# Decoder layer on eight cores: side pieces of latent attention in an order of their own per engine and in free banks, and the second latent pass in blocks

## The edit

- The second half of the latent pass is no longer one loop over the contraction with four blocks in each step: each block is finished by itself (`latents(4)` to `latents(7)`). The scores of the first two pairs of stick heads stand between the blocks.
- The common list `SIDE_SLOTS` is replaced by one order for each engine. A piece goes to a bank out of `SIDE_BANK` (0, 2, 4, otherwise 7), and TensorE waits, at written places, for the reading of the piece that last used the bank.
- The squares and sums of the first four latent blocks move from ScalarE to VectorE, ahead of the first scan, and those of the last four from VectorE to ScalarE.
- GpSimd makes the rotary keys right after the latents' roots, and no longer splits a weight; the split goes to VectorE. Each power is waited for by its name.
- The gate weights get other places in SBUF, and their loads and those of the last early weights other times of issue. `g_row`, `qtok` and `low_sq2` move too.
- In latent attention the scores of head 3 come before the transposes of head 1's weights.

```diff
...
-GATE_PIECES = [(172, 176, 180, 184), (112, 124, 184, 140), (124, 140, 128, 144), (76, 80, 84, 88)]
+GATE_PIECES = [(172, 176, 180, 184), (124, 140, 128, 144), (132, 148, 112, 184), (124, 140, 128, 144)]
...
-SIDE_SLOTS = [[[("qup", 0)], [("qup", 1), ("ckT", 0)], [("ckT", 1), ("g", 0), ("gs", 0), ("ckT", 2), ("ckT", 3)]],
-              [[("kv", 0)], [("kv", 1)], [("kv", 2), ("g", 1), ("gs", 1), ("kv", 3)]],
-              [[("kv", 4)], [("kv", 5)], [("kv", 6), ("g", 2), ("gs", 2), ("kv", 7), ("qTn", 0)]],
-              [[("qTr", 0)], [("krT", 0)], [("krT", 1), ("g", 3), ("gs", 3)]]]
...
+PE_SIDES = [("qup", 0), ("ckT", 0), ("ckT", 1), ("g", 0), ("kv", 0), ("gs", 0), ("kv", 1), ("kv", 2), ("g", 1), ("qup", 1), ("ckT", 2), ("gs", 1), ("kv", 3), ("ckT", 3), ("g", 2), ("kv", 4), ("kv", 5), ("kv", 6), ("kv", 7), ("qTn", 0), ("gs", 2), ("krT", 0), ("g", 3), ("krT", 1), ("qTr", 0), ("gs", 3)]
+ACT_SIDES = [("qup", 0), ("ckT", 0), ("ckT", 1), ("g", 0), ("kv", 0), ("kv", 1), ("kv", 2), ("g", 1), ("qup", 1), ("ckT", 2), ("kv", 3), ("ckT", 3), ("g", 2), ("kv", 4), ("kv", 5), ("kv", 6), ("kv", 7), ("qTn", 0), ("krT", 0), ("g", 3), ("krT", 1), ("qTr", 0)]
+DVE_SIDES = [("ckT", 0), ("ckT", 1), ("gs", 0), ("gs", 1), ("ckT", 2), ("ckT", 3), ("gs", 2), ("qTn", 0), ("krT", 0), ("krT", 1), ("qTr", 0), ("gs", 3)]
+SQUARE_ORDER = [("kv", 0), ("kv", 1), ("kv", 2), ("qup", 0), ("qup", 1), ("kv", 3), ("kv", 4), ("kv", 5), ("kv", 6), ("kv", 7)]
+SIDE_BANK = {("ckT", 0): 4, ("ckT", 1): 0, ("kv", 0): 0, ("kv", 2): 0, ("qup", 1): 2, ("ckT", 2): 0, ("kv", 3): 2, ("kv", 4): 0, ("kv", 6): 0, ("qTn", 0): 2, ("gs", 2): 4, ("krT", 0): 0, ("krT", 1): 0, ("qTr", 0): 4}
 
...
-        for i in range(I_QUP + 1, N_EARLY):
-            load_early(i)
-        sp.wait_ge(sem["e_mm"], NT)
-        load_gate(1, (0,))
-        sp.wait_ge(sem["s_qk"], 1)
-        load_gate(1, (1, 3))
-        sp.wait_ge(sem["side_mm"], SIDE_AT["g", 0] + 1)
-        load_gate(1, (2,))
-        sp.wait_ge(sem["side_mm"], SIDE_AT["g", 1] + 1)
-        load_gate(2, (0, 1))
+        load_early(I_UK)
         sp.wait_ge(sem["s_qk"], 2)
-        load_gate(2, (2, 3))
-        sp.wait_ge(sem["side_mm"], SIDE_AT["kv", NT - 1] + 1)
+        load_gate(1, range(4))
+        load_early(I_UK + 1)
+        sp.wait_ge(sem["s_qk"], 3)
+        sp.wait_ge(sem["side_mm"], side_mm_count(("g", 0)))
+        load_gate(2, range(4))
+        load_early(I_UV)
+        sp.wait_ge(sem["side_mm"], side_mm_count(("g", 1)))
         load_gate(3, range(4))
...
-        inverse_root(LOW_ROW, NT)
-        inverse_root(LOW_ROW, NT, NT)
-
-        pool.wait_ge(sem["w_h"], I_UK + 1)
-        pool.wait_ge(sem["w_l"], I_UK)
-        s = EARLY_SLOT[I_UK]
-        G.tensor_tensor(WL[s][:, 0:width(I_UK)], raw[s][:, 0:width(I_UK)], WH[s][:, 0:width(I_UK)], ALU.subtract).then_inc(sem["w_l"], 1)
-        inverse_root(QN_ROW, MH)
...
+        inverse_root(LOW_ROW, NT)
+        inverse_root(LOW_ROW, NT, NT)
         rotary_key()
-
-        pool.wait_ge(sem["q_done"], 2)
-        G.memset(QR2[ROPE:P, :, :].bitcast(F32), 0.0).then_inc(sem["qr_zero"], 1)
-        pool.wait_ge(sem["qr_zero"], 1)
-
...
-        for u in range(2):
-            stick_omb(u)
-            stick_beta(u)
-        for m in range(4):
-            low_squares(m)
-        for m in range(4, NT):
-            act.wait_ge(sem["e_mm"], m + 1)
-            act.wait_ge(sem["low_copied"], m)
-            A(low[:, m, :], ps[:, LOW_BANK[m], 0:LOW], ACT.Copy).then_inc(sem["low_copied"], 1)
-        split(11)
...
-        for i in range(SBH // 2 - 1):
-            stick_omb(2 * i + 2)
-            stick_copy(2 * i)
-            sides(SIDE_SLOTS[i][0])
-            stick_beta(2 * i + 2)
-            stick_omb(2 * i + 3)
-            stick_copy(2 * i + 1)
-            sides(SIDE_SLOTS[i][1])
-            stick_beta(2 * i + 3)
-            if i == 0:
-                split(12)
-            sides(SIDE_SLOTS[i][2])
-            if i == 1:
-                split(13)
-        stick_copy(SBH - 2)
...
+        side("qup", 0)
+        stick_omb(0)
+        low_squares(4)
+        stick_beta(0)
+        stick_omb(1)
+        split(I_UK)
+        stick_beta(1)
+        low_squares(5)
+        low_squares(6)
+        stick_omb(2)
+        stick_omb(3)
+        stick_copy(0)
+        stick_beta(2)
+        low_copy(7)
+        side("ckT", 0)
+        side("ckT", 1)
+        side("g", 0)
+        low_squares(7)
+        stick_beta(3)
+        side("kv", 0)
+        stick_copy(1)
+        split(I_QUP + 2)
+        squares_of("kv", 0)
+        stick_omb(4)
+        stick_beta(4)
+        side("kv", 1)
+        stick_copy(2)
+        stick_omb(5)
...
-        stick_scan(0)
-        stick_product(0)
-        low_means(0)
-        stick_scan(1)
-        stick_product(1)
-        latents_normed(0)
-        low_squares()
-        split(11)
...
-        low_sums()
-        low_means(1)
-        for i in range(SBH // 2 - 1):
-            stick_scan(2 * i + 2)
-            sides(SIDE_SLOTS[i][0])
-            stick_product(2 * i + 2)
-            stick_scan(2 * i + 3)
-            if i == 0:
-                latent_query_means()
-            sides(SIDE_SLOTS[i][1])
-            stick_product(2 * i + 3)
-            if i == 0:
-                latents_normed(1)
-            elif i == 1:
-                latent_queries()
-            sides(SIDE_SLOTS[i][2])
-            if i == 1:
-                dve.wait_ge(sem["w_l"], I_UK + 1)
-                split(13)
...
+        for m in range(4):
+            low_out(m)
+        low_squares()
+        low_sums()
+        low_means(0)
+        low_out(4)
+        stick_scan(0)
+        low_out(5)
+        latents_normed(0)
+        stick_product(0)
+        low_out(6)
+        stick_scan(1)
+        stick_product(1)
+        split(I_UK)
+        stick_scan(2)
+        stick_product(2)
+        side("ckT", 0)
+        side("ckT", 1)
+        low_means(1)
+        stick_scan(3)
+        stick_product(3)
+        side("gs", 0)
+        latents_normed(1)
+        split(I_QUP + 2)
+        stick_scan(4)
+        stick_product(4)
+        key_sums(0)
+        stick_scan(5)
+        stick_product(5)
+        key_sums(1)
+        side("gs", 1)
+        side("ckT", 2)
+        key_sums(2)
+        latent_query_means()
+        key_sums(3)
+        side("ckT", 3)
+        latent_queries()
+        stick_scan(6)
+        stick_product(6)
+        stick_scan(7)
+        key_sums(4)
+        stick_product(7)
+        key_sums(5)
...
-        for hf in range(2):
+        for kt in range(KD):
...
+            pe.wait_ge(sem["w_l"], I_E + kt // 4 + 1)
+            wh, wl = hl(I_E + kt // 4, (4, LOW))
+            for m in range(4):
+                if kt == 0:
+                    values_out(LOW_BANK[m])
+                last = three(ps[:, LOW_BANK[m], 0:LOW], [h[:, 0, kt, m * P:(m + 1) * P] for h in (hH, hL)], (wh[:, kt % 4, :], wl[:, kt % 4, :]), kt == 0, kt == KD - 1)
+                if kt == KD - 1:
+                    last.then_inc(sem["e_mm"], 1)
+
+        def latents(m):
+
+            if m == 6:
+                pe.wait_ge(sem["qp_l"], 1)
+            elif m < 6:
+                pe.wait_ge(sem["low_copied"], m - 3)
             for kt in range(KD):
...
-                for m in range(4 * hf, 4 * hf + 4):
-                    if kt == 0:
...
-                    last = three(ps[:, LOW_BANK[m], 0:LOW], [h[:, m // 4, kt, m % 4 * P:(m % 4 + 1) * P] for h in (hH, hL)], (wh[:, kt % 4, :], wl[:, kt % 4, :]), kt == 0, kt == KD - 1)
-                    if kt == KD - 1:
-                        last.then_inc(sem["e_mm"], 1)
-                if hf and kt == 3:
-                    last.then_inc(sem["pe_chunk"], 1)
-                if hf and kt == 2:
-                    pe.wait_ge(sem["cq_copied"], 1)
-                    stick_scores(0)
+                last = three(ps[:, LOW_BANK[m], 0:LOW], [h[:, 1, kt, (m - 4) * P:(m - 3) * P] for h in (hH, hL)], (wh[:, kt % 4, :], wl[:, kt % 4, :]), kt == 0, kt == KD - 1)
+            last.then_inc(sem["e_mm"], 1)
+
+        def evacuated(what, g):
+
+            if what in ("ckT", "qTn", "qTr", "krT", "gs"):
+                pe.wait_ge(sem["side_v"], side_v_count((what, g)))
+            else:
+                pe.wait_ge(sem["side_a"], side_a_count((what, g)))
 
...
-            n = SIDE_AT[what, g]
-            if n:
-                pe.wait_ge(sem["side_a"], side_a_count(SIDE[n - 1]))
-                pe.wait_ge(sem["side_v"], side_v_count(SIDE[n - 1]))
-            else:
-                pe.wait_ge(sem["low_copied"], NT)
+            b = side_bank((what, g))
             if what == "krT":
                 pe.wait_ge(sem["kr_done"], 2)
                 for t in range(4):
-                    last = turn(ps[:, 7, t * P:(t + 1) * P], krr[:, 4 * g + t, :, :].rearrange("p e n -> p (e n)"))
+                    last = turn(ps[:, b, t * P:(t + 1) * P], krr[:, 4 * g + t, :, :].rearrange("p e n -> p (e n)"))
```

(260 more changed lines are left out.)

224 lines of the change are left out of this document (100 added, 124 removed).

## What the kernel has to compute

```python
shift1, scale1, gate1, shift2, scale2, gate2 = split(silu(c) @ w_ada + b_ada)
h = rms_norm(x, norm_attn) * (1 + scale1) + shift1
q_sb, k_sb, v_sb, c_q, c_kv, k_rope = split(h @ w_in)      # 512, 512, 512, 384, 256, 64
o_sb = stick_breaking_attention(q_sb, k_sb, v_sb)          # 8 heads of 64; reverse cumsum of log(1 - sigmoid(z))
q  = rms_norm(rms_norm(c_q) @ w_q_up)                      # 4 heads of 128 + 64 (rotary)
kv = rms_norm(c_kv) @ w_kv_up                              # 4 heads: k_nope 128, v 128
k_nope, k_rope = rms_norm(k_nope), rope(rms_norm(k_rope))
o_mla = causal_softmax_attention(q, concat(k_nope, k_rope), v)
x = x + gate1 * (concat(rms_norm(o_sb), rms_norm(o_mla)) @ w_out)
h = rms_norm(x, norm_ffn) * (1 + scale2) + shift2
return x + gate2 * ((silu(h @ w_gate) * (h @ w_up)) @ w_down)
```

## The kernel as it stood

| | |
|---|---|
| median of 3 runs | 424.2 us (421.95 to 424.76) |
| the profiled execution | 422.57 us |
| its span on the slowest core | 420.6 us (all cores 409.9 to 420.6) |
| TensorE busy | 370.0 us, 88% |
| VectorE busy | 274.6 us, 65% |
| ScalarE busy | 205.1 us, 49% |
| GpSimd busy | 46.7 us, 11% |
| chain that ended last | TensorE 76%, ScalarE 7%, "issue" 7%, VectorE 7%, DMA 2% |

### Its profile

How to read it: one execution, slowest core, us unless ns; L and a number is a source line. 1 busy time by engine, 2 the same in 40 slices (tenths; PEclk the granted TensorE clock), 3 DMA queues, 4 the chain that set the end, 5 groups by cost and what they waited for, 6 DMA issues and landing times.

```text
span 420.6 us, 5268 instructions; the slowest of 8 cores (409.9 to 420.6 us)
## 1 busy us (share of the span) xinstructions
PE 370.0 (88%) x2103; PEld 295.0 (70%) x2103; DVE 274.6 (65%) x304; ACT 205.1 (49%) x254; POOL 46.7 (11%) x41
## 2 busy tenths in 40 slices
PE   0779989999999999994687866999988999999996
PEld 0546777888888999873154534669967788888884
DVE  0463777969943233379329584456767988888992
ACT  3310625450133130485136566667757677877850
POOL 1000000000000000037900353220000000000000
PEclk9989999999999889999569999999989999999999
DMA  6999906558540509106200505804399999999931
GB/s 176 345 333 320 340 5 255 165 197 269 191 175 0 182 0 291 65 12 211 78 0 2 199 2 163 337 1 152 93 306 323 350 339 348 346 347 344 341 163 50
DMA packets 16456, 82.19 MB, mean 195 GB/s; under 512 B 2096, under 2 KB 2224, under 8 KB 10032
## 3 DMA queue, kind: packets, MB, share of 16 engines
q1 hardware_dynamic: 16432, 81.86, 57.8%
HBM read 81.33 MB, written 0.52 MB: 195 GB/s over the span
## 4 chain that ended last, share of the span: by engine, by line
PE 76%; ACT 7%; issue 7%; DVE 7%; DMA 2%; SPq 1%; POOL 0%; POOLq 0%; DVEq 0%; ACTq 0%
PE ps L1353 18%; PE ps L1355 18%; PE ps L1354 18%; PE ps L1349 4%; PE ps L1484 3%; PE ps L1586 2%; PE ps L1361 2%; PE ps L1620 2%; DMA x_in<-xT 2%; PE ps L1514 2%; PE ps L1390 1%; PE ps L1470 1%; PE ps L1588 1%; DVE sq_sum L940 1%; DVE x_in L927 1%
## 5 line engine op out<-in xcount | busy, mean ns | idle before, releaser
L870 DVE TENSOR_TENSOR dL<-draw,dH 128x2048 fp32r<-128x2048 f32 x36 | 81.0, 2287 | 7.8 <-ACT dH L566 7.7
L566 ACT ACTIVATE dH<-draw 128x2048 fp32r<-128x2048 f32 x36 | 67.4, 1916 | 5.2 <-PE ps L1355 3.0
L483 POOL TENSOR_TENSOR rms<-ms,nhalf 128x1 f32<-128x1 f32 (+3 forms) x12 | 20.6, 1713 | 227.5 <-DVE ms L882 219.5
L1353 PE MATMUL ps<-WH,hH 128*128 128x512 f32 (+1 forms) x128 | 45.1, 352 | 0.6 <-DVE low L1075 0.6
L1354 PE MATMUL ps<-WL,hH 128*128 128x512 f32 (+1 forms) x128 | 44.7, 349 | 0.0
L1355 PE MATMUL ps<-WH,hL 128*128 128x512 f32 (+1 forms) x128 | 44.7, 349 | 0.0
L1353 PE MATMUL ps<-dH,h2H 128*128 128x512 f32 x88 | 35.2, 400 | 1.3 <-DVE h2L L1314 1.3
L1355 PE MATMUL ps<-dH,h2L 128*128 128x512 f32 x88 | 34.4, 391 | 0.0
L1354 PE MATMUL ps<-dL,h2H 128*128 128x512 f32 x88 | 34.3, 390 | 0.0
L866 DVE TENSOR_TENSOR WL<-raw,WH 128x2048 fp32r<-128x2048 f32 (+4 forms) x13 | 24.1, 1857 | 11.7 <-ACT WH L556 11.5
L593 ACT ACTIVATE hH<-x_in,mod 128x512 fp32r<-128x512 f32 x16 | 11.5, 723 | 39.4 <-DVE x_in L927 39.4
(11 more groups left out here) (268 smaller groups left out, 792.8 us busy)
## 6 DMA issues: line engine op xcount, KB each, us to landing
draw<-gu SPq DMA_DIRECT2D x22, 1024.0 KB, 11.3
draw<-down SPq DMA_DIRECT2D x11, 1024.0 KB, 13.0
ada<-ada SPq DMA_DIRECT2D x8, 1024.0 KB, 14.0
ada<-ada SPq DMA_DIRECT2D x16, 512.0 KB, 5.1
gate_w<-ada_g SPq DMA_DIRECT2D x16, 512.0 KB, 6.9
x_in<-xT SPq DMA_DIRECT2D x8, 512.0 KB, 10.4
draw<-wout SPq DMA_DIRECT2D x4, 1024.0 KB, 12.4
raw<-w_q SPq DMA_DIRECT2D x4, 896.0 KB, 6.9
```

Of the source, the lines that this page charges most:

```text
L483: G.tensor_tensor(rms[:, row, at0:at0 + n], ms[:, row, at0:at0 + n], nhalf[:, 0:n], ALU.pow).then_inc(sem["pow_done"], 1)
L566: A(late_high(j)[:], draw[j % NR][:], ACT.Copy).then_inc(sem["d_h"], 1)
L870: V.tensor_tensor(dL[j % NR][:], draw[j % NR][:], late_high(j)[:], ALU.subtract).then_inc(sem["d_l"], 1)
L1353: mm(out, lhs[0], rhs[0], start=first, stop=False, skip_group_check=shared)
```

## Measured

Faster: a run takes 5.5% less time than it did.

The changed kernel takes 399.72 us in the median (399.11 to 400.74) against 424.04 us for the kernel before in the same runs: a ratio of 0.9452, with a 95% interval of 0.9415 to 0.9488, or 24.3 us less. Every ratio here is taken between fast runs alone, because now and then a run of either kernel falls into a slower state in which one die has a lower granted clock. In the profiled execution the slowest core went from 420.6 to 397.8 us, by 22.8 us.

A forecast was written before the change was run, and what follows sets the result against it. No engine was taken as full; TensorE had most work, with engines in fixed orders waiting for each other. 12.5 us of idle time plus 4 of clock, less 2 of new waits, left about 14: 410 us, 402 to 419 in 8 of 10.

The forecast's parts named there:

- I let half of the idle time stay, which gives 12.5 us: Between about 160 and 285 us, half of TensorE's 25.5 us of idle time was to go, a gain of 12.5 us.
- The 2 us set aside for new waits where attention begins: Where attention begins, 2 us were to be lost to new waits, since loads and copies there move too.
- The clock term: From 190 to 220 us TensorE's granted clock was 0.66; full clock would save about 6 us, of which 4 were counted.
- the blocks help by filling the time of the first scans: Blocks of the second latent pass were to fill the time of the first pairs' scans, 2.29 us each; no separate gain.
- The hole of 5.67 us: TensorE's worst wait, at 194.5 us, ended by a latent transpose awaiting VectorE's turn in the common order through one bank.
- The other side: Late gate loads or GpSimd powers each round keep TensorE idle and the clock low: 430 us; slower by over 1%: 0.05.

## Looking back

### Why the prediction was wrong

**Direction and place were right.** It was said that TensorE is idle for 25.5 us between 160 and 285 us, that no engine is full there, and that the feed-forward stage moves up whole. The time fell by 24.3 us, from 424.04 to 399.72. All of it was won before the first key split, and what follows the attention weights took 128.6 us before and 128.8 after.

**The step that failed** is "I let half of the idle time stay, which gives 12.5 us". No row stood behind the half. Up to the first key split (VectorE's first low part of a transposed key of the latent attention), TensorE's idle time fell from 23.9 to 3.9 us: 20.0 us instead of 12.5. The reason is that 18.1 of the 23.9 us were waits ahead of side pieces, most of them for the one bank to be read out, and of these 1.9 us were left. The 2 us set aside for new waits where attention begins did not come on top; the 3.9 us hold all waits that were left, new ones too. For the profiled executions the account is: 14.5 us summed, 7.5 more of idle time, 2.0 that were set aside in vain, 1.3 more from the clock, less 2.6 that came back later, which gives the 22.8 us (up to rounding). The medians moved 1.5 us more than the profiled executions did.

**The clock term was nearly right.** 4 of 6 us were counted on; busy time for the same matmuls fell by 5.3 us, at a granted clock of 0.98 for 0.90. Part may have been given back later: from the key split to the last attention weights the clock was 0.94 where it had been 1.00, and that stretch grew by 2.4 us, though it also had 19 more matmuls.

**The main cause is the wait for a bank, and it had no price of its own in the forecast.** In the kernel before, each of the side pieces waited until the one before had been read out of the one bank. With the change as it is but all pieces in that bank again, the kernel took 437.03 us where the kernel before took 437.52 in the same runs: nothing was left of the gain. TensorE then waited 16 times ahead of a side piece, 18.2 us in sum; the changed kernel has three waits of any kind there, 3.4 us in sum. The cleanest pair has the latent pass in one loop in both and differs in the banks alone, in the same runs: 422.39 us with four banks and 444.62 with one. Of the 22.2 us between them, 20.3 are won up to the key split: 15.5 us of idle time, and 4.9 us of busy time for the same matmuls, at a granted clock of 0.94 for 0.90 (up to rounding).

Most of those waits are too short to catch the eye and the profile calls many of them "issue", but they could have been summed in the trace of the kernel before: 15 waits ahead of side pieces, 18.1 us, of which two were long (5.67 and 2.26 us) and thirteen short (0.6 to 1.6 us, 10.2 us in sum). Three of the short ones in that trace:

```profile
207.86 2.07 PE L1588 MATMUL ps<-g_row,per_group 128*128 128x512 f32 x2 [0.71 <-ACT g_row L709]
...
249.04 1.92 PE L1586 MATMUL ps<-gate_w,silu_c 128*32 128x512 f32 x16 [0.69 <-ACT kn L711]
...
253.64 0.47 PE L1353 MATMUL ps<-WH,ckTH 128*128 128x512 f32 x1 [0.83 <-issue]
```

Taken off with the clock's 6 us that gives 400 us. The sum would have named the term, but to hit the time so closely takes luck: it leaves out that some waits stay and that 2.6 us come back later, and two other waits, of 1.76 us each for ScalarE, went as well.

The Trainium skill says the same in "Perfetto Trace Analysis", section "Matmuls": independent groups of matmuls should rotate through different PSUM banks, so that the read-out of one overlaps the matmuls of the next. This trace agrees, with 18.2 us of waits in one bank and 3.4 in four. The Trainium skill's page "PSUM — Partial Sum Buffer", in "PSUM bank collisions raise a hardware error", says why the wait cannot just be left out: TensorE must not write a bank that another engine is reading. No run here tried it.

**The banks did not do it alone.** Given to the kernel before with its common order, a second bank brought 10.9 us (413.02 against 423.96), as one wait of 5.9 us for VectorE's late read-out stayed. With the latent pass put back into one loop, but banks and orders as changed, the ratio was 0.963 instead of 0.945: the blocks, with the work that hangs on them, are worth about a third of the gain. 4.8 of the 8.3 us lost there were one wait for a latent transpose to be read out; that the blocks help by filling the time of the first scans, as was forecast, is not shown. With pass and bank both put back, the ratio was 1.014 (1.008 to 1.020): the new orders, moved squares and loads, which were made for the rest of the change, bring nothing without it.

**The hole of 5.67 us could not be won by itself.** The prediction called it the worst. With one read-out moved ahead in VectorE's order in the kernel before, it shrank to 1.1 us, the next wait grew from 2.3 to 7.6 us, and the time stayed (ratio 0.998). The two waits together hang on VectorE's read-out of the second transpose, which came no sooner. Only the whole change took both away.

**The other side did not come.** It was feared that gate loads or GpSimd's powers would come late in each round. The loads took 8.1 us to land instead of 6.9, and no engine waited for one. GpSimd did delay VectorE (below); the longest wait of TensorE from 190 us to the key split was 1.9 us.

### What to carry to other kernels

When pieces of side work go through one PSUM bank, sum every wait ahead of such a piece in the timeline, the short ones too: here 18.1 of the 23.9 us idle stood there, in 15 waits, and the thirteen short ones (10.2 us) were more than the two long ones. Do not price a long wait by its length; find out what the next piece in the same bank waits for, since a move that shortens the one may lengthen the other. Change free banks and the orders of the engines together: a second bank alone brought 10.9 us, the orders with one bank and the pass in one loop took 1.4% longer than the kernel before, and all of it together brought 24.3 us.

### What the runs showed of the hardware

VectorE and GpSimd held each other up. In the changed kernel GpSimd's rotary chain falls on VectorE's fifth and sixth scan. GpSimd's steps of 128x512 took 1.27 us each before, when VectorE was idle beside them; after the change, in the timeline of GpSimd:

```profile
198.72 2.28 POOL L511 TENSOR_TENSOR krn<-krn,rows 128x512 f32<-128x512 f32 x1
201.07 3.14 POOL L514 TENSOR_TENSOR krc<-krn,trig 128x512 f32<-128x512 f32 x1
204.18 2.27 POOL L514 TENSOR_TENSOR krs<-krn,trig 128x512 f32<-128x512 f32 x1
...
217.87 3.62 POOL L533 TENSOR_TENSOR kn<-kn,rms 128x2048 f32<-128x2048 f32 x1
```

and in that of VectorE:

```profile
199.78 3.36 DVE L1170 TENSOR_TENSOR_SCAN left<-omb 128x1023 f32<-128x1023 f32 x1
203.24 2.06 DVE L1176 TENSOR_TENSOR beta<-beta,left 128x1024 f32<-128x1024 f32 x1
...
217.94 3.70 DVE L1239 TENSOR_TENSOR qrot<-rope_c,rope_s 128x128 f32<-128x128 f32 x1
```

The scan takes 2.29 us when alone, the product 1.23. (In the kernel before, one such product took 3.95 us beside GpSimd's product of 128x2048.) The small `qrot` step takes 0.28 us alone; here it lasts 3.70 us and ends at 221.64, just after GpSimd's product, which ends at 221.49. The Trainium skill says in "SBUF — State Buffer", section "Who interferes with whom", that the two engines share one pair of ports as an exclusive lock, which a VectorE instruction with two SBUF inputs and a GpSimd instruction that reads SBUF contend for; this trace agrees, with the 0.28 us that became 3.70. The chain of the changed kernel runs through these stretched scans, so this is what its next version would look at; no run tried it.

One set of runs can differ from another by more than a change brings. The kernel before took 424.0 us in one set and 437.5 us in another, on another chip. The granted clocks of its cores were 0.951 to 0.977 in the median run of the first and 0.909 to 0.933 in that of the second. There was one set on each of these chips, so whether it is the chip or the moment is not shown. Compare times within one set only.
